# Early transfers placed by phase, constants packed, caches in contiguous rows, three first chunks by segments

**Profiler page.** How to read it: one execution, slowest core, us unless ns; L and a number is a source line. 1 busy time by engine, 2 the same in 40 slices (tenths; PEclk the granted TensorE clock), 3 DMA queues, 4 the chain that set the end, 5 groups by cost and what they waited for, 6 DMA issues and landing times.

```text
span 1301.6 us, 24182 instructions; the slowest of 8 cores (1287.8 to 1301.6 us)
## 1 busy us (share of the span) xinstructions
PE 1240.8 (95%) x8221; PEld 710.2 (55%) x8221; DVE 684.0 (53%) x1276; ACT 377.1 (29%) x760; POOL 291.7 (22%) x433
## 2 busy tenths in 40 slices
PE   3998899989999999999999899999999999999997
PEld 2554555545555556646655546655555555565663
DVE  4443345435566756656667334555655665743344
ACT  2111230224344315434443101313433433310112
POOL 2110122112333313223333101113223211411102
PEclk9999899989999999999999999999999999999998
DMA  7797999994344345434548756747832571574652
GB/s 177 105 163 159 182 178 171 179 195 78 53 85 81 53 82 112 78 54 75 94 129 191 208 94 101 160 71 149 183 78 46 85 159 50 131 184 76 107 88 97
DMA packets 50206, 154.28 MB, mean 119 GB/s; under 512 B 6088, under 2 KB 9032, under 8 KB 49800
## 3 DMA queue, kind: packets, MB, share of 16 engines
q0 software_dynamic: 35136, 109.59, 50.2%
q1 hardware_dynamic: 14664, 42.97, 9.8%
q10 hardware_dynamic: 288, 0.18, 0.0%
HBM read 228.14 MB, written 24.65 MB: 194 GB/s over the span
## 4 chain that ended last, share of the span: by engine, by line
PE 83%; DMA 7%; DVE 5%; issue 4%; ACT 1%; DVEq 0%; POOL 0%; ACTq 0%; SPq 0%; POOLq 0%
PE ps L383 43%; PE ps L402 24%; PE ps L425 7%; PE ps L574 5%; DMA gus<-wgu 3%; DMA gus<-keep 2%; DMA wds<-wd 1%; PE ps L370 1%; DMA xres<-xin 1%; DVE th L921 1%; PE ps L477 1%; PE ps L419 1%; PE ps L564 1%; DVE qkr L990 1%; DVE yg L1060 1%
## 5 line engine op out<-in xcount | busy, mean ns | idle before, releaser
L383 PE MATMUL ps<-hT,gus 128*128 128x384 bf16 (+1 forms) x4224 | 684.9, 321 | 28.3 <-DMA gus<-wgu 11.7
L383 PEld LDWEIGHTS ps<-hT,gus 128*128 128x128 bf16 x4224 | 412.2, 99 | 279.0 <-issue 51.3
L402 PE MATMUL ps<-wds,hid 128*128 128x512 bf16 (+1 forms) x1540 | 347.5, 380 | 3.6 <-DMA wds<-wd 3.5
L686 ACT ACTIVATE th<-ps 128x384 f32<-128x384 f32 (+1 forms) x264 | 125.0, 474 | 608.1 <-PE ps L383 603.3
L921 DVE SCALAR_TENSOR_TENSOR th<-th,ps 128x384 f32<-128x384 f32 (+1 forms) x264 | 140.2, 531 | 266.5 <-ACT th L686 266.1
L402 PEld LDWEIGHTS ps<-wds,hid 128*128 128x128 bf16 (+1 forms) x1540 | 149.2, 99 | 176.3 <-issue 10.6
L1222 POOL TENSOR_TENSOR stat<-stat,mhalf 128x1 f32<-128x1 f32 x121 | 81.0, 673 | 451.3 <-DVE stat L877 444.3
L939 DVE SCALAR_TENSOR_TENSOR xres<-ps,xres 128x512 f32<-128x512 f32 x140 | 96.5, 690 | 151.8 <-PE ps L402 151.2
L925 DVE TENSOR_TENSOR hid<-ps,th 128x384 bf16<-128x384 f32 (+1 forms) x264 | 141.5, 536 | 45.3 <-PE ps L383 31.6
L1211 POOL DMA_DIRECT2D gus<-wgu x110 | 60.6, 551 | 383.3 <-PE ps L383 346.1
L425 PE MATMUL ps<-wreg,hTm 128*128 128x512 bf16 (+1 forms) x552 | 115.2, 352 | 0.0
(11 more groups left out here) (104 smaller groups left out, 611.2 us busy)
## 6 DMA issues: line engine op xcount, KB each, us to landing
gus<-wgu POOLq DMA_DIRECT2D x110, 512.0 KB, 7.1
wds<-wd POOLq DMA_DIRECT2D x72, 384.0 KB, 7.5
keep<-gus SPq DMA_DIRECT2D x22, 512.0 KB, 8.5
gus<-keep POOLq DMA_DIRECT2D x22, 512.0 KB, 4.8
xres<-xin SPq DMA_DIRECT2D x18, 512.0 KB, 12.3
yout<-xres SPq DMA_DIRECT2D x17, 512.0 KB, 4.5
wds<-wd POOLq DMA_DIRECT2D x24, 256.0 KB, 7.4
wreg<-win POOLq DMA_DIRECT2D x8, 448.0 KB, 10.8
```

The source lines that it names most:

```text
L383: i = e.matmul(ps[:, b, 0:w], lhsT=gus[q % 3][:, half + kc * 128: half + (kc + 1) * 128], rhs=hT[:, kc, st:st + w], start=(kc == 0), stop= ...
L402: i = e.matmul(ps[0:cols, b, :], lhsT=hid[:, c, j * P:j * P + cols], rhs=wds[m][:, c, :], start=(c == 0), stop=(c == HC - 1))
L686: e.activation(out=th[n % 2][:, 0:w], in_=ps[:, RING_NO["g", n] % 3, 0:w], func=AF.Tanh, scale=0.5).then_inc(S["a_th"], 1)
```

**Old kernel.**

| what | value |
|---|---|
| time, median of 3 runs | 1301.9 us (1298.1 to 1309.46) |
| the profiled execution's own time | 1303.12 us |
| its span, slowest core (3) | 1301.6 us |
| spans of the eight cores | 1287.8 to 1301.6 us |
| TensorE busy | 1240.8 us, 95% |
| granted TensorE clock, core 3, mean | 0.986 |
| granted clock in 20 to 60, 100 to 150, 240 to 280 us | 0.91, 0.94, 0.87 |
| DMA busy share in 20 to 60, 60 to 100, 240 to 280 us | 0.59, 1.03, 1.03 |
| issue to landing, 86 to 150 us: caches v and k; gate and up chunks (median) | 20.2, 23.5; 13.7 us |
| issue to landing, 188 to 280 us: w_out (median); gate and up chunks (median) | 15.5; 11.9 us |
| gate and up chunks over the whole span, median | 7.1 us |

**Computes.**

```python
def _ffn_half(x, g, wg, wu, wd):
    h = _rmsnorm(x, g)
    return x + 0.5 * ((jax.nn.silu(h @ wg) * (h @ wu)) @ wd)

# one layer; 4 x 4096 prompt rows and 128 x 4 sample rows of 1024
x = _ffn_half(x, norm_ffn1, ffn1_gate, ffn1_up, ffn1_down)        # d_ff = 2816
q, k, v, u, gv = _in_proj(_rmsnorm(x, norm_mix), w_in, g_v)       # 1024 -> 1792
ya = sliding_window_attention(rope(q), rope(k), v, sinks)         # window 128; samples use the caches
yg = _gmlp(u, gv, w_s, b_s)                                       # chunks of 128
x = x + concat(_rmsnorm(ya), _rmsnorm(yg)) @ w_out
x = _ffn_half(x, norm_ffn2, ffn2_gate, ffn2_up, ffn2_down)
y = _rmsnorm(x, norm_final)
```

**Change tried.** The nine constants travel as three packed tensors and dmask, at unit 9 instead of at the start, and are used from unit 12. The first three x tiles are issued first; the other three wait until chunk 0 of the gate and up weights has landed. Chunk 0 is issued after the second x tile has landed, chunk 2 after the fifth. ScalarE scales x tiles 3, 4 and 5 in place of VectorE. The first six units are the first segments of chunks 0, 1, 2 and then their second segments. The caches come from copies that the host laid out in contiguous rows, at unit 22, and the next six x tiles at units 25 to 30 instead of 26, 30, ... 46. w_in moves from units 50, 53, ... 71 to 51 to 61, w_out from 76, 78, ... 90 to 62 to 69. The first eight parts of the down weights are issued one to two units later; in later phases four of eight are issued six units later.

```diff
-SETUP_KV = 30
-FIRST_WIN = 50
+SETUP_C = 12
+SETUP_KV = 26
 MIX_DELAY = (6, 0, 0)
+WIN_AT = (51, 54, 56, 57, 58, 59, 60, 61)
+WOUT_AT = (62, 63, 64, 65, 66, 67, 68, 69)
@@ make_units
             if s == 0 and h == 0:
-                order[1], order[2] = order[2], order[1]
+                order[0:6] = [(c, si) for si in range(2) for c in range(3)]
@@ make_wd_parts
-    at = {u: (0, 0, k // 4, k % 4) for k, u in enumerate((5, 8, 11, 14, 16, 18, 19, 21))}
+    at = {u: (0, 0, k // 4, k % 4) for k, u in enumerate((7, 10, 13, 16, 18, 20, 22, 23))}
...
-            at[start + nd + 2 + 4 * k] = nxt + (1, k)
+            at[start + nd + 8 + 4 * k] = nxt + (1, k)
@@ act_program (new; prep_sum of tiles 3, 4, 5 moves here too)
+        def prep_scale(s, j):
+            n = PREP_NO[s, j]
+            e.wait_ge(S["p_rp"], n + 1)
+            e.wait_ge(S["pe_nt"], n - 1)
+            e.activation(out=xsp[n % 2][:, :], in_=x_row(s, j), func=AF.Identity,
+                         scale=stat[:, 16 + n % 8:17 + n % 8]).then_inc(S["v_xsp"], 1)
...
+            if u in (0, 1, 2):
+                prep_sum(0, 3 + u)
+                prep_scale(0, 3 + u)
@@ pool_program
+        prep_rsqrt(0, 0)
+        e.wait_ge(d_x[1], 16)
         load_gu(0)
-        prep_rsqrt(0, 0)
+        prep_rsqrt(0, 1)
         load_gu(1)
-        prep_rsqrt(0, 1)
         prep_rsqrt(0, 2)
-        for j in range(3, GT):
-            prep_rsqrt(0, j)
+        prep_rsqrt(0, 3)
+        e.wait_ge(d_x[4], 16)
         load_gu(2)
+        prep_rsqrt(0, 4)
+        prep_rsqrt(0, 5)
...
-            if FIRST_WIN <= u < FIRST_WIN + 24 and (u - FIRST_WIN) % 3 == 0:
-                load_w_in((u - FIRST_WIN) // 3)
-            if FIRST[1] + 8 <= u < FIRST[1] + 24 and u % 2 == 0:
-                load_w_out((u - FIRST[1] - 8) // 2)
+            if u in WIN_AT:
+                load_w_in(WIN_AT.index(u))
+            if u in WOUT_AT:
+                load_w_out(WOUT_AT.index(u))
@@ sp_program
-        for gt in range(GT):
+        for gt in range(3):
             load_x(gt)
-        for dst, src in ((gvg[:, :], gvg_d[:, :]), (esink[:, :], sinks_d[:, :]), (wsraw, wsT_d[:, :]), (trilT, trilT_d[:, :]),
-                         (bsT[:, :], bsT_d[:, :]), (ws4r[:, :], ws4_d[:, :]), (tril4[:, :], tril4_d[:, :]),
-                         (rep[:, :], rep_d[:, :]), (dmask[:, :], dmask_d[:, :])):
-            e.dma_start(out=dst, in_=src).then_inc(S["d_c1"], 16)
+        e.wait_ge(S["d_gu0"], 16)
+        for gt in range(3, GT):
+            load_x(gt)
...
-            if u == 22:
-                e.wait_ge(S["pe_u"], 21)
-                e.dma_start(out=cvst.rearrange("p (b d) -> p b d", b=16), in_=cv_d.rearrange("b s d -> s b d")
-                            ).then_inc(S["d_cv"], 16)
+            if u == SETUP_C - 3:
+                e.wait_ge(S["pe_u"], u)
+                for dst, src in ((wst, wst_d), (cst, cst_d), (small, small_d), (dmask, dmask_d)):
+                    e.dma_start(out=dst[:, :], in_=src[:, :]).then_inc(S["d_c1"], 16)
+            if u == SETUP_KV - 4:
                 e.wait_ge(S["pe_u"], 22)
-                e.dma_start(out=ckst.rearrange("p (b d) -> p b d", b=16), in_=ck_d.rearrange("b s d -> s b d")
-                            ).then_inc(S["d_ck"], 16)
-            if 26 <= u < 50 and u % 4 == 2:
-                if u < 34:
-                    e.wait_ge(S["pe_dn"], u - 22)
-                else:
-                    e.wait_ge(S["pe_u"], u - 12)
-                load_x(GT + (u - 26) // 4)
+                e.dma_start(out=ckst, in_=ckT_d[:, :]).then_inc(S["d_ck"], 16)
+                e.wait_ge(S["pe_dn"], 1)
+                e.dma_start(out=cvst, in_=cvT_d[:, :]).then_inc(S["d_cv"], 16)
+            if 25 <= u < 31:
+                e.wait_ge(S["pe_dn"], u - 22)
+                load_x(GT + u - 25)
...
             if FIRST[STAGED] + 6 <= u < FIRST[STAGED] + 21 and (u - FIRST[STAGED]) % 3 == 0:
+                e.wait_ge(S["pe_u"], 2 * NFC * STAGED + u - FIRST[STAGED])
                 load_x(NX + 1 + (u - FIRST[STAGED] - 6) // 3)
```

More of the change, by code:

```diff
@@ L167, in make_ring @@
         if u == 2:
-            for j in range(3, GT):
-                take_prep(0, j)
+            take_prep(0, 3)
+        if u == 3:
+            take_prep(0, 4)
+            take_prep(0, 5)
         if x[0] == "gu":
@@ L237, in build_program @@
     cv_d = din("cv", [16, P, 128])
+    ckT_d = din("ckT", [P, 2048])
+    cvT_d = din("cvT", [P, 2048])
     wgu_d = [din(f"wgu{f}", [NFC, P, 2048]) for f in range(2)]
@@ L243, in build_program @@
     gfm_d = din("gfm", [P, 32])
[L244 to L251, removed]
+    cst_d = din("cst", [P, 536])
+    wst_d = din("wst", [P, 1152])
+    small_d = din("small", [4, 128])
     dmask_d = din("dmask", [64, 64], BF16)
@@ L278, in build_program @@
     gfm = sb("gfms", [P, 4, 8], F32)
-    gvg = sb("gvgs", [P, 512], F32)
-    esink = sb("esink", [P, 8], F32)
+    cst = sb("cst_s", [P, 536], F32)
     wsT = sb("wsTb", [P, 8, 128], BF16)
-    bsT = sb("bsTs", [P, 16], F32)
-    ws4r = sb("ws4r", [4, 32], F32)
-    tril4 = sb("tril4s", [4, 32], F32)
+    small = sb("small_s", [4, 128], F32)
     ws4b = sb("ws4b", [4, 8, 4], BF16)
@@ L311, in build_program @@
     d_y = [es.enter_context(nc.semaphore(f"d_y{i}")) for i in range(NX)]
+    gvg = cst[:, 0:512]
+    esink = cst[:, 512:520]
+    bsT = cst[:, 520:536]
+    ws4r = small[:, 0:32]
+    tril4 = small[:, 32:64]
+    repf = small[:, 64:128]
     identb = masks[:, 4, :]
@@ L319, in build_program @@
     vaugc_s = wreg[:, 16384:18464]
-    wsraw = wreg[:, 18464:20512].bitcast(F32)
-    trilT = wreg[:, 20512:20768].bitcast(F32)
+    wst = wreg[:, 18464:20768].bitcast(F32)
+    wsraw = wst[:, 0:1024]
+    trilT = wst[:, 1024:1152]
     kTc = wreg[:, 0:4096].rearrange("p (b g s) -> p b g s", b=16, g=2)
@@ L375, in gate_up @@
             n, q = gu_no(s, c, si), NFC * s + c
-            if si == 0 or q == 0:
+            if si == 0:
                 e.wait_ge(S[f"d_gu{q % 3}"], 16 * (q // 3 + 1))
@@ L612, in setup @@
         def setup(u):
-            if u == 4:
+            if u == SETUP_C + 1:
                 e.wait_ge(S["v_setup"], 1)
@@ L617, in setup @@
                 i.then_inc(S["pe_bs"], 1)
-            if u == 6:
+            if u == SETUP_C + 3:
                 e.wait_ge(S["a_bsamp"], 1)
@@ L635, in pe_program @@
             if u == 2:
-                for j in range(3, GT):
-                    norm_transpose(0, j)
+                norm_transpose(0, 3)
+            if u == 3:
+                norm_transpose(0, 4)
+                norm_transpose(0, 5)
             if UNITS[u][0] == "gu":
@@ L835, in setup @@
         def setup(u):
-            if u == 3:
-                e.wait_ge(S["d_c1"], 144)
+            if u == SETUP_C:
+                e.wait_ge(S["d_c1"], 64)
                 e.activation(out=esink[:, :], in_=esink[:, :], func=AF.Exp).then_inc(S["a_esink"], 1)
-            if u == 5:
+            if u == SETUP_C + 2:
                 e.wait_ge(S["pe_bs"], 1)
@@ L852, in setup @@
                              func=AF.Copy).then_inc(S["a_ktc"], 1)
+        e.wait_ge(S["v_half"], 1)
+        e.activation(out=stat[:, 31:32], in_=mhalf[:, :], func=AF.Square)
         e.dma_start(out=masks[:, :, :], in_=masks_d.rearrange("p (m q) -> p m q", m=5)).then_inc(S["d_c0"], 16)
         e.dma_start(out=gfm[:, :, :], in_=gfm_d.rearrange("p (g k) -> p g k", g=4)).then_inc(S["d_c0"], 16)
-        e.wait_ge(S["v_half"], 1)
-        e.activation(out=stat[:, 31:32], in_=mhalf[:, :], func=AF.Square)
-        for j in range(GT):
+        for j in range(3):
             prep_sum(0, j)
         for u in range(NU + TAIL):
+            if u in (0, 1, 2):
+                prep_sum(0, 3 + u)
+                prep_scale(0, 3 + u)
             if u < NU and UNITS[u][0] == "gu":
@@ L1127, in setup @@
         def setup(u):
-            if u == 3:
-                e.wait_ge(S["d_c1"], 144)
+            if u == SETUP_C:
+                e.wait_ge(S["d_c1"], 64)
+                e.tensor_copy(out=rep[:, :], in_=repf)
                 e.tensor_copy(out=identf[:, :], in_=identb)
@@ L1137, in setup @@
                 e.memset(vaugc_s.rearrange("p (b g d) -> p b g d", b=16, g=2)[:, :, :, 64:65], 1.0).then_inc(S["v_setup"], 1)
-            if u == 7:
+            if u == SETUP_C + 4:
                 e.wait_ge(S["pe_ws"], 1)
@@ L1151, in dve_program @@
         prep_mean(0, 0)
+        prep_scale(0, 0)
         prep_mean(0, 1)
-        prep_scale(0, 0)
+        e.wait_ge(S["d_c0"], 32)
+        prep_scale(0, 1)
+        prep_gain(0, 0)
         prep_mean(0, 2)
-        prep_scale(0, 1)
-        e.wait_ge(S["d_c0"], 32)
-        prep_gain(0, 0)
+        prep_gain(0, 1)
         prep_scale(0, 2)
-        prep_gain(0, 1)
         prep_gain(0, 2)
         for u in range(NU + TAIL):
[L1162 to L1167, removed]
+            if u in (0, 1, 2):
+                prep_mean(0, 3 + u)
             if u == 2:
```

(21 more changed lines are left out.)

**Estimate beforehand.** The prediction took TensorE, busy 95% of the span, as the bound, with late transfers in the first 290 us to recover. It summed 4 + 9 + 5 = 18 us, ending near 1285 us, range 1275 to 1299.

**Outcome.** The kernel now needs 0.98% more time.

| | before | after |
|---|---|---|
| median | 1301.9 us | 1317.53 us |
| ratio, 95% interval | | 1.0098 (1.0072 to 1.0123) |
| the profiled execution's own time | 1303.12 us | 1318.26 us |
| slowest core, its span | core 3, 1301.6 us | core 6, 1316.6 us |

The account below looks back on a forecast made before the run.

Parts of the forecast that it names:

- 9 us of waiting: Gate, up and down weight waits of TensorE after the start: of 15 us waiting, 9 us were counted on to go.
- 5 us of slow clock: Slow units after those four waits, 1.5 to 2.6 us each, about 8 us: 5 us were counted on to go.
- makes some new lateness: w_in and w_out, 5.8 MB in about 45 us beside the down weights: some new lateness, no size of its own.
- the three chunk waits: TensorE's three later waits for gate and up chunks, 11.7 us together: most of that should go.
- strongest way to slower: Queue pushed back at the second slot's head: four chunks 4 us late, 2 us slow clock each, no start gain; about 1310 us.
- I take 4 us net: At the start: x[2] and the first product some 4 to 6 us earlier, part given back, 4 us gained net.
- the late third chunk: At the start: third chunk issued behind x[4] and needed after two units instead of four, giving back part of the gain.
- Packing the constants and moving a scale to ScalarE change nothing after the start.: Packed constants and the scale on ScalarE: no effect claimed once the start is over.
- should remove the wait for the down weight: First down phase: contiguous caches, earlier x loads and w_out out of the next slot remove TensorE's 3.5 us down weight wait.

**Why the prediction was wrong.**

The prediction was 1285 us, range 1275 to 1299, as a gain of 18 us: 4 us at the start, 9 us of waiting and 5 us of slow clock from 86 to 290 us. It gave a chance of 0.35 to a time within 1% of the kernel before and 0.05 to one slower by over 1%. Measured were 1317.5 us, ratio 1.0098 (1.0072 to 1.0123), on the border between those two.

**The main cause.** The change has two separate costs. One is w_in and w_out packed into units 51 to 69: put back where they were, with start and constants mended, they gave 13.7 us (ratio to the kernel before from 1.0057 to 0.9952). The other lies in the first 22 units, the new start and constants that come too late: mended, with w_in and w_out put back, they gave 12.1 us (1.0045 to 0.9952). With both undone the kernel takes 1294.0 us, where the changed one takes 1317.5 and the one before 1301.9 us.

Taken back alone they gave only 6.9 us (w_in and w_out) and 5.3 us (start and constants) by the ratios, together 19 us. Why each alone gave less is not shown: in the profiled executions the slowest spans go from 1316.6 to 1303.4 us and to 1305.8 us with one of them taken back and to 1291.9 us with both, which simply adds (13.2 and 10.8 against 24.7 us). These were the fastest executions of the two kernels with one fault left, so the traces can't settle it.

**The burst "makes some new lateness".** The prediction said so of w_in and w_out. This is the step that failed most: the prediction took off 9 us of waiting and 5 us of slow clock for the down weight and the three chunk waits together, with the burst counted in. In its place the waits of the slowest core in that stretch rose from 15.2 to 20.8 us, and the granted clock from 240 to 280 us was 0.83 where it was 0.87. GpSimd issues all these casting transfers, and the trace of the changed kernel shows what stood ahead of the chunk that slot 1 lacked (start, length, engine, tiles, on core 6; wds are parts of the down weights):

```profile
224.77 1.12 POOL L1280 DMA_DIRECT2D wreg<-wout  x2
225.85 0.56 POOL L1232 DMA_DIRECT2D wds<-wd  x1
226.38 1.09 POOL L1280 DMA_DIRECT2D wreg<-wout  x2
227.41 0.91 POOL L1232 DMA_DIRECT2D wds<-wd  x1
228.31 1.07 POOL L1280 DMA_DIRECT2D wreg<-wout  x2
...
239.43 0.53 POOL L1225 DMA_DIRECT2D gus<-wgu  x1 [10.05 <-PE ps L388]
```

Six parts of w_out and two of the down weights went out in 5 us; parts of w_out took 25.2 us to land (median, 188 to 280 us) against 15.5 us before, and the chunk issued at 239.43 took 22.53 us. TensorE used up the two chunks it still had and waited 13.0 us, then ran two units in 7.78 us where 5.2 us is usual. From the start of slot 1 to the first projection every core took 39.4 to 42.6 us, where it was 26.2 to 30.8 us. With w_in and w_out back it was 26.2 us on all eight.

The Trainium skill, DMA: Bandwidth & Descriptors, "Two DMAs through the same engine are not ordered", says that within one queue of one DMA engine descriptors start in order. The late landing of a chunk issued behind eight other transfers of the same queue agrees with it. The prediction named such a backlog as its strongest way to slower, and had it as four chunks 4 us late, with 2 us of slow clock each; it was one wait of 13.0 us with 2.6 us of slow clock. (Its 24 us on 1301.9 us make 1326 us; the 1310 us that it gave for this case takes off some 16 us that it doesn't name.)

**"I take 4 us net" for the start.** The first product did start sooner, at 16.47 us on core 3 and 18.21 us on core 6, not 21.05 us. What followed on core 6 of the changed kernel (L662 is the sum of squares of an x tile, L388 the product):

```profile
18.21 5.61 PE L388 MATMUL ps<-hT,gus 128*128 128x384 bf16 x24 [1.59 <-DVE hT L915]
22.87 1.06 ACT L662 ACTIVATE junk<-xres 128x1024 bf16<-128x1024 f32 x1 [11.07 <-DMA xres<-xin]
24.92 0.57 POOL L1225 DMA_DIRECT2D gus<-wgu  x1
27.46 2.01 PE L388 MATMUL ps<-hT,gus 128*128 128x384 bf16 x8 [3.63 <-DVE th L938]
32.74 5.28 PE L388 MATMUL ps<-hT,gus 128*128 128x384 bf16 x16 [2.42 <-DMA gus<-wgu]
41.45 9.64 PE L388 MATMUL ps<-hT,gus 128*128 128x384 bf16 x48 [2.27 <-DVE hT L915]
54.26 22.64 PE L388 MATMUL ps<-hT,gus 128*128 128x384 bf16 x128 [3.16 <-DMA gus<-wgu]
```

In ScalarE's program the sum and the scale of tile 3 now stand ahead of the first tanh, and in the trace it ran them in that order: the sum waited until 22.87 us for x[3], the tanh began at 26.18 us, and TensorE waited 3.63 us for the gate product behind it, which frees the accumulator bank that the next unit writes. The third chunk, behind x[4], was issued at 24.92 us and cost another 2.42 us, the fourth 3.16 us. In all this stop and go the granted clock from 20 to 60 us was 0.79 on core 6; it was 0.91 on core 3, a leading core, and 0.91 on core 3 before. The prediction had counted the late third chunk, but not ScalarE's order. Six units were done at 47.3 us on core 3 and 54.3 us on core 6 (where the seventh begins; on the other trailing cores at 48.8 to 51.3 us), and at about 46.9 us on core 3 before (the sixth begins at 44.20, and two take 5.31 us). So where the prediction had 4 us gained, the new start lost: with the start put back alone the kernel took 1313.6 us (ratio 1.0094, not 1.0098), since the constants still held the trailing cores, and with the constants used later as well the old start was worth 2 us (1311.6 to 1309.4 us), no more than the intervals leave open.

**"Packing the constants and moving a scale to ScalarE change nothing after the start."** This was wrong for the constants. They were issued at unit 9 and waited for at unit 12, three units or 7.8 us later. On core 6 the last was issued at 65.66 us and took 13.91 us; VectorE, which had to wait with the gate products behind it, held TensorE 4.6 us, and two units then took 7.36 us. Core 3 issued its own at 56.66 us and lost nothing. In the kernel before they were issued behind x, from 4.2 to 14.3 us, and in the trace of core 3 no engine waited for them. Used at unit 20 instead, they let unit 22 start at 96.9 to 97.8 us on the later core of each pair instead of 101.9 to 105.6 us, and the kernel took 1311.6 us.

**Contiguous cache rows and x in the down phase "should remove the wait for the down weight".** The wait grew, from 1.4 to 3.5 us (no such wait on core 6) to 5.8 to 7.8 us on the eight cores, because the down weights were issued one to two units later; the prediction did not price that. With the first eight parts at their old units, besides the mended start, constants and burst, it was 1.1 to 3.2 us. So the later issue made it grow, and the contiguous rows did not remove it. What this part of the change did remove are the waits for chunks right behind this phase: from 132 to 205 us every core of the kernel before waited 2.3 to 5.6 us for them, and no core of the changed kernel waited at all. With the down weights back, the stretch from unit 22 to slot 1 took 120.4 to 124.4 us against 124.2 to 131.8 us before, 5 us less on the mean. Whether the contiguous rows or the earlier x tiles did this was not tried alone.

**What was right.** The stretch from the first to the last projection took 792.6 to 793.3 us instead of 803.5 to 806.6 us. With w_in and w_out put back it was 795.2 to 799.7 us, so some 7 us of that gain are not the burst's. On the slowest core with start, constants and burst mended, the 5.6 us of waits for kept chunks in the later slots are gone (one of 3.0 us that the trace gives no cause for is new), and the waits for fresh chunks in this stretch are 3.6 us where there was one of 4.5 us; this leaves about half of the 7 us without a row that gives it. Which of the changed placements did this, the down weights six units later above all, was not tried alone.

**The metric.** The slowest core sets the time, and the prediction argued from one core. The losses in the first 22 units fell on one core of each pair, and that core is the slowest.

**What to carry to other kernels.**

Moving transfers into a phase where TensorE needs few of them only helps if the queue is empty again when the next phase asks: count what stands ahead of the first transfer that is needed there, and issue that one first. A load that is moved from the start to the middle needs the latency of the middle: 14 us here for 8 KB behind 0.85 MB, where three units gave 7.8 us. Two such faults can look small one at a time (5.3 and 6.9 us here, 19 us together, by the ratios), so undo them together as well as one by one before judging either.

**What the runs showed that was not expected.**

Two cores of a pair run the same program on different data, and a late load parted them by 12 to 18 us, while with start, constants and burst mended the eight spans lay within 7 us (1285.2 to 1291.9 us; 9 to 11 us in the other executions). When only the constants were used later the leading cores, too, became slower (1301.1 to 1308.8 us instead of 1297.5 to 1304.3 us in the profiled executions, some 2 us on the mean in the others), and the chunk wait at slot 1 on the slowest core longer (16.8 us instead of 13.0 us). It may be that a partner that is 15 us late keeps out of the way of the bursts; no run tried it by itself. The Trainium skill, HBM Reference, "Specifications (TRN2)", says that the two NeuronCores of a domain share its bandwidth. No run here shows the share; that the spans part within pairs agrees with it.
